# Half of the sample's cached keys transposed by SyncE's transposing transfers instead of by TensorE

**Trace summary.** The page is one execution under the profiler, slowest core; times in us unless marked ns, Lnnn a source line. Parts: engine busy times, 40 slices in busy tenths (PEclk is TensorE's granted clock), DMA queues, the critical chain, the costliest instruction groups (busy, mean ns, idle before and its releaser), DMA issues.

```text
span 2028.8 us, 31206 instructions; the slowest of 8 cores (2014.6 to 2028.8 us)
## 1 busy us (share of the span) xinstructions
PE 1880.6 (93%) x11792; PEld 920.2 (45%) x11792; DVE 865.0 (43%) x1499; ACT 644.8 (32%) x1170; POOL 128.1 (6%) x187
## 2 busy tenths in 40 slices
PE   5799878898999999999989999999899999999996
PEld 2344344454344454544444444455443444444444
DVE  2454534454424133142256766554542513224136
ACT  2565644565421210101121222356542110110115
POOL 2000000001101010000100000000111000000000
PEclk8899878999999999999998999999999999999999
DMA  9754332634557282342142000533555623023004
GB/s 178 154 127 96 77 75 33 104 64 73 84 93 98 45 120 36 58 71 32 13 84 31 1 2 17 94 53 63 84 83 94 94 43 63 1 32 63 1 1 168
DMA packets 114334, 136.92 MB, mean 67 GB/s; under 512 B 8261, under 2 KB 78125, under 8 KB 114157
## 3 DMA queue, kind: packets, MB, share of 16 engines
q0 software_dynamic: 90640, 99.76, 32.7%
q1 hardware_dynamic: 21597, 32.96, 5.9%
q10 hardware_dynamic: 1952, 2.21, 0.4%
HBM read 212.66 MB, written 14.58 MB: 112 GB/s over the span
## 4 chain that ended last, share of the span: by engine, by line
PE 84%; ACT 5%; DVE 4%; DMA 3%; issue 3%; SPq 1%; POOL 0%; DVEq 0%; ACTq 0%; POOLq 0%
PE pb L702 68%; PE pb L1194 7%; PE pb L1219 3%; DMA slots<-w_up 2%; ACT hA L1441 2%; PE pb L1133 2%; DVE hA L1890 1%; SPq L486 1%; DMA W<-ck 1%; PE pb L935 1%; PE pb L1032 1%; PE pb L806 1%; PE pb L1153 0%; DMA hA<-x_p 0%; PE pb L1123 0%
## 5 line engine op out<-in xcount | busy, mean ns | idle before, releaser
L702 PE MATMUL pb<-hA,slots 128*128 128x512 bf16 x3904 | 876.4, 384 | 18.7 <-DVE hA L1890 6.7
L702 PEld LDWEIGHTS pb<-hA,slots 128*128 128x128 bf16 x3904 | 380.5, 99 | 480.6 <-issue 49.2
L2173 DVE TENSOR_TENSOR W<-W,pb 128x512 bf16<-128x512 f32 x168 | 115.5, 688 | 493.1 <-PE pb L702 379.9
L1703 ACT ACTIVATE W<-pb 128x512 f32<-128x512 f32 x168 | 100.3, 597 | 694.3 <-PE pb L702 585.1
L702 PE MATMUL pb<-W,slots 128*128 128x512 bf16 x1120 | 244.9, 379 | 4.2 <-DVE W L2249 3.4
L2194 DVE TENSOR_TENSOR xT<-xT,pb 128x512 f32<-128x512 f32 x256 | 172.2, 686 | 111.8 <-PE pb L702 75.1
L1890 DVE SCALAR_TENSOR_TENSOR hA<-xT,prm,W 128x512 bf16<-128x512 f32 x192 | 131.6, 745 | 89.5 <-ACT W L1462 89.5
L702 PEld LDWEIGHTS pb<-W,slots 128*128 128x128 bf16 x1120 | 108.6, 98 | 134.8 <-issue 6.1
L1194 PE MATMUL pb<-hA,slots 128*128 128x512 bf16 x576 | 143.8, 376 | 0.0
L1905 DVE TENSOR_TENSOR xT<-xT,pb 128x512 f32<-128x512 f32 x128 | 84.7, 684 | 78.8 <-PE pb L702 78.7
L702 PE MATMUL pb<-slots 128*128 128x512 bf16 x512 | 115.4, 385 | 0.0
(11 more groups left out here) (289 smaller groups left out, 1660.2 us busy)
## 6 DMA issues: line engine op xcount, KB each, us to landing
W<-ck POOLq DMA_DIRECT2D x32, 512.0 KB, 5.3
W<-cv POOLq DMA_DIRECT2D x32, 512.0 KB, 6.5
slots<-w_gate POOLq DMA_DIRECT2D x12, 768.0 KB, 10.2
slots<-w_up POOLq DMA_DIRECT2D x12, 768.0 KB, 13.7
slots<-w_down POOLq DMA_DIRECT2D x6, 1536.0 KB, 21.1
W<-W SPq DMA_DIRECT2D x96, 67.5 KB, 2.8
slots<-w_in_odd POOLq DMA_DIRECT2D x10, 512.0 KB, 9.3
slots<-wq_x POOLq DMA_DIRECT2D x8, 512.0 KB, 9.8
```

The source lines that it names most:

```text
L702: inst = p.e.matmul(out, lhsT=l, rhs=r, start=start and i == 0, stop=stop and i == n - 1)
L1703: p.e.activation(out=silu_buf(p), in_=bk(("g", l, f, t))[:, :], func=AF.Silu).then_inc(*T.tick("a_silu", (l, f, t), frees=("g", l, f, t)))
L2173: p.e.tensor_tensor(out=act[:, f - g_first(g), t, :], in0=silu_buf(p), in1=bk(("u", l, f, t))[:, :], op=ALU.mult).then_inc(*T.tick("v_act" ...
```

**Old kernel.**

| what | value |
|---|---|
| median of 3 runs | 2029.74 us (2028.14 to 2151.36) |
| the profiled execution: time, span of its slowest core | 2030.43 us, 2028.8 us |
| spans of the 8 cores | 2014.6 to 2028.8 us |
| mean granted TensorE clock of the cores | 0.959 to 0.962 |
| busy: TensorE, VectorE, ScalarE, GpSimd | 1880.6, 865.0, 644.8, 128.1 us |
| chain that ended last: TensorE, ScalarE, VectorE, DMA | 84%, 5%, 4%, 3% |
| DMA: bytes moved by the core, mean rate | 136.92 MB, 67 GB/s |

**Task.**

```python
def _cross_attn(h, k, v, wq, wo):
    n, t, _ = h.shape
    q = (h @ wq).reshape(n, t, X_HEADS, X_HEAD_DIM)              # 4 heads of 256
    s = jnp.einsum('nthd,nmhd->nhtm', q, k).astype(jnp.float32) * (X_HEAD_DIM ** -0.5)
    a = jax.nn.softmax(s, axis=-1).astype(v.dtype)
    o = jnp.einsum('nhtm,nmhd->nthd', a, v).reshape(n, t, D_MODEL)
    return o @ wo

def _trunk(x, mem_k, mem_v, hist_a, hist_b, hist_d, pos0, W):
    ...
        h = _rmsnorm(x, W['norm_x'][layer])
        x = x + _cross_attn(h, mem_k[layer], mem_v[layer], W['wq_x'][layer], W['wo_x'][layer])
        h = _rmsnorm(x, W['norm_ffn'][layer])
        x = x + _swiglu(h, W['w_gate'][layer], W['w_up'][layer], W['w_down'][layer])
    ...
```

**Patch.** For each of the 32 pairs of layer and sample token, TensorE transposes positions 0 to 127 only, into one PSUM bank, and ScalarE copies it as before. Positions 128 to 255 go straight from `KV` to `KTs` by a transposing transfer (128 x 1024 bf16, 256 KB) that SyncE issues. It waits for the keys and, as VectorE's copy did, for the scores of the token before. VectorE's copy is gone. The scores wait for the transfer (`d_skt`) where they waited for VectorE, and GpSimd's reloading of a key buffer waits for the transfer besides TensorE.

```diff
@@ sp_prog @@
                 p.wait_ge("a_tok", key)
                 e.dma_start(out=dst, in_=tok[i % 2][0:n, :]).then_inc(*T.land("d_otok%d" % (i % 2), key))
+            sp_skt(p, 0)
             for q in range(8):
...
             p.wait_ge("a_tok", "pd")
             e.dma_start(out=o_pd[:, :], in_=toko[0][0:2, :]).then_inc(*T.land("d_otok0", "pd"))
+            sp_skt(p, 1)
             p.wait_ge("m_out", ("a1", S))
...
+        def sp_skt(p, l):
+
+            if l == 0:
+                p.wait_ge("m_conv", (3, 3))
+            else:
+                p.wait_ge("m_out", ("m1", 3, 7))
+            for n in range(NS):
+                p.wait_ge("d_kv%d" % (n % 2), ("k", l, n))
+                if n:
+                    p.wait_ge("m_ss", (l, n - 1))
+                p.e.dma_start_transpose(out=KTs[:, :, 128:256], in_=KV[n % 2][:, 1, :]).then_inc(*T.land("d_skt", (l, n)))
@@ pool_cache @@
             if kind == "k":
                 if n >= 2:
                     p.wait_ge("m_skt", (layer, n - 2))
+                    p.wait_ge("d_skt", (layer, n - 2))
                 src, r = ck, n % 2
             else:
                 if n < 2:
                     p.wait_ge("m_skt", (layer, 14 + n))
+                    p.wait_ge("d_skt", (layer, 14 + n))
...
@@ pe_attn_sample @@
                 p.wait_ge("a_skt", (l, n))
-                p.wait_ge("v_skt", (l, n))
+                p.wait_ge("d_skt", (l, n))
...
-                for mc in range(2):
-                    b = p.bank(("skt", l, n, mc))
-                    for ec in range(8):
-                        i = e.transpose(out=bf(b)[:, ec * 128:(ec + 1) * 128], in_=KV[n % 2][:, mc, ec * 128:(ec + 1) * 128], identity=ident_b[:])
-                    i.then_inc(*T.tick("m_skt", (l, n, mc)))
-                T.tick("m_skt", (l, n), 0)
+                b = p.bank(("skt", l, n))
+                for ec in range(8):
+                    i = e.transpose(out=bf(b)[:, ec * 128:(ec + 1) * 128], in_=KV[n % 2][:, 0, ec * 128:(ec + 1) * 128], identity=ident_b[:])
+                i.then_inc(*T.tick("m_skt", (l, n)))
...
@@ dve_attn_sample @@
             for n in range(NS):
-                if n:
-                    p.wait_ge("m_ss", (l, n - 1))
-                p.wait_ge("m_skt", (l, n, 1))
-                e.tensor_copy(out=KTs[:, :, 128:256], in_=bf(T.bank_of["skt", l, n, 1]).rearrange("p (a t) -> p a t", t=128)).then_inc(
-                    *T.tick("v_skt", (l, n), frees=("skt", l, n, 1)))
                 yield
```

More of the change, by code:

```diff
@@ L60 @@
     "v_const", "v_prm", "v_hist", "v_h", "v_ht", "v_add", "v_zh", "v_za", "v_sconv", "v_lnt", "v_lny", "v_pool", "v_pooled", "v_zbh",
-    "v_max", "v_rec", "v_pn", "v_qm", "v_skt", "v_smax", "v_spn", "v_pm", "v_act", "v_vst", "v_vn", "v_vt", "v_vb", "v_yg", "v_sg", "v_gd",
+    "v_max", "v_rec", "v_pn", "v_qm", "v_smax", "v_spn", "v_pm", "v_act", "v_vst", "v_vn", "v_vt", "v_vb", "v_yg", "v_sg", "v_gd",
     "v_dc", "v_dy", "v_ys", "v_y", "v_kt1", "v_vp1",
@@ L151 @@
     matmul = transpose = activation = tensor_tensor = tensor_scalar = scalar_tensor_tensor = tensor_copy = op
-    memset = affine_select = iota = reciprocal = tensor_reduce = bn_stats = bn_aggr = dma_start = op
+    memset = affine_select = iota = reciprocal = tensor_reduce = bn_stats = bn_aggr = dma_start = dma_start_transpose = op
 class Real:
@@ L162, in __init__ @@
         self.dma_start = e.dma_start
+        if "sp" in names:
+            self.dma_start_transpose = e.dma_start_transpose
         if "pe" in names:
@@ L1671, in act_attn_sample @@
                     p.wait_ge("m_ss", (l, n - 1))
-                p.wait_ge("m_skt", (l, n, 0))
-                e.activation(out=KTs[:, :, 0:128], in_=bf(T.bank_of["skt", l, n, 0]).rearrange("p (a t) -> p a t", t=128), func=AF.Copy).then_inc(
-                    *T.tick("a_skt", (l, n), frees=("skt", l, n, 0)))
+                p.wait_ge("m_skt", (l, n))
+                e.activation(out=KTs[:, :, 0:128], in_=bf(T.bank_of["skt", l, n]).rearrange("p (a t) -> p a t", t=128), func=AF.Copy).then_inc(
+                    *T.tick("a_skt", (l, n), frees=("skt", l, n)))
                 yield
```

**Estimate beforehand.** The prediction took TensorE to bound layer 0's key steps. From 2030 us it took 16 us for transposes saved and put back 10 us for overrun short steps and late key loads, giving 2024 us, range 2011 to 2110 us.

**After the run.** New time over old: 1.0103, so slower.

The changed kernel is slower: 2051.73 us against 2029.17 us of before, a ratio of 1.0103 with a 95% interval of 1.0084 to 1.0121, which is about 21 us. The forecast was 2024 us, 6 us faster.

A forecast was written before the change was run, and what follows sets the result against it.

The forecast's parts named there:

- the likeliest class: Whole kernel: time within 2% of before, chance 0.62; faster by over 2% had 0.02, slower by over 2% 0.36.
- TensorE is the bound, and 8 fewer transposes save 16 us at most: Layer 0's key steps: TensorE busy 107.78 of 112 us; dropping 8 of 16 transposes saves 0.5 us in each of 32 steps.
- VectorE's copies would bring nothing: Key steps: VectorE's 32 copies go, but it is busy 52.92 of 112 us and off the chain, so no gain.
- The transfer takes 5 to 7 us, twice a plain one: Transposing transfer in key steps: twice a plain one's 2.7 us or a little more, with DMA engines 43% busy.
- That fits into most steps and overruns the short ones by about 1 us: Transfer against steps of 5.2 to 8.8 us: short ones overrun by about 1 us.
- 10 us are put back: Allowance for overrun short steps and late key loads together: 10 us of the 16 us saving.
- The key buffers come free later and the next load has little slack: GpSimd's key loads: buffer free some 5 us later, leaving a 5.3 us load little slack in two steps of 13.7 us.
- The strongest way to the other side: Key steps: a transposing transfer of 12 us makes every step 12, not some 8 us, about 2140 us; no separate chance.
- The plain 256 KB transfer with 2.7 us as the yardstick: Basis for the transfer estimate: a plain transfer of the same size from SyncE's queue lands in 2.7 us.

**Why the prediction was wrong.**

The changed kernel took 1.0103 times the time of before, 21 us more, where 6 us less were forecast. The measured time lies in the stated range of 2011 to 2110 us and in the likeliest class, within 2%, but the direction was wrong, and part of the range was there for a path that did not occur. The main cause is that the scores of a token wait on TensorE for the transposing transfer, which may start only when the scores of the token before have freed the one buffer: TensorE stood 18.4 to 38.7 us for it, 27.5 us on the mean of the cores, against 14.4 us that it saved. With a second buffer, and so an earlier start, that wait was gone on every core, and the same transfers made the kernel 10 us faster than before (ratio 0.9952) and not 21 us slower.

- *TensorE is the bound, and 8 fewer transposes save 16 us at most.* Right. The transposes of a step took 0.55 us on the chain of waits where they took 1.00, so 0.45 us less each, 14.4 us in 32 steps. That VectorE's copies would bring nothing also held: its busy time fell by 20 us, and without any wait for the transfer, in the run with two buffers, the gain was 10 us, no more than TensorE's saving.
- *The transfer takes 5 to 7 us, twice a plain one.* Right in the middle (6.1 us on the slowest core, 4.7 to 5.5 us on the others), and taken for the whole. The landings ran from 3.1 us to 14.1 us, according to what else the DMA engines had to do: 3.1 us in the middle for those that started over 4 us into a key load (GpSimd's load of 512 KB of keys), 6.8 us for those that started together with one.
- *That fits into most steps and overruns the short ones by about 1 us; for this and the later key loads 10 us are put back.* Here the forecast failed. The mechanism, a wait of the scores for a late landing, was named; its size was not added up from steps, and it measured 27.5 us on the mean of the cores. 12 of 32 steps on the slowest core were overrun (9 on the mean), by 3.2 us on average (38.7 / 12) and 8.6 us at most. The sum took one middle value for the landing and set it against the step. A wait is only ever added, though: a transfer that lands early gives nothing back, and a late one costs its whole excess. Two things that the sum left out made the late ones. First, weight loads: 18.1 of the 27.5 us fell to the second and the last two tokens of a layer, whose transfers shared the DMA engines with the output weights and the feed-forward weights (up to 14.1 us), and the trace before had shown such loads landing in 11.5 us (output weights) and 8.1 to 17.2 us (gate and up weights) there. Second, coupling: a landing that TensorE waits for releases the next transfer (after the scores) and the next key load at once, so that after a late one the next starts together with 512 KB of keys; transfers that started within 2 us of a key load's start hold 8.9 of the other 9.4 us.
- *The key buffers come free later and the next load has little slack.* A small term. With transfers that nothing read, beside the work of before, the kernel was 5 us slower and TensorE waited 4.7 to 8.6 us for keys, 2.6 to 5.5 us before. In the changed kernel TensorE never waited for keys; it came later to them.
- *The strongest way to the other side: every transfer so slow that each step lasts 12 us, 2140 us.* The right direction by a wrong path. No such uniform slowness appeared; the loss came from a third of the steps or fewer (8 to 12 of 32 on the eight cores).
- *The plain 256 KB transfer with 2.7 us as the yardstick.* It moved larger pieces and met fewer loads. A plain transfer in the place of the transposing one (which leaves the transposition out) gave a ratio to before of 0.9964 in 2 KB pieces and of 1.0058 in 256-byte pieces. Compared at the same point of another load, the small pieces cost 0.6 us beside no other load (2.91 against 2.31 us), 1.8 us when starting with a key load (6.86 against 5.04) and 4.5 us beside the output weights (12.99 against 8.54), and the transposing 0.4 us at most. What separates the forecast's transfer from the yardstick is thus the load that it starts beside first, the small pieces next, and hardly the transposing.

The metric made it worse: it takes the slowest core, and the cores that before lay within 14 us of each other now lie within 35 us. Core 0 itself grew by 35.2 us (2016.1 to 2051.3) from the one profiled execution to the other, of which 38.7 - 14.4 = 24.3 us are the wait less the saving. The other 11 us go with TensorE's clock, described below: in the two stretches of the sample's keys (340 to 530 and 1320 to 1500 us) the mean granted clock of this core fell from 0.97 and 0.99 to 0.91 and 0.94. TensorE worked there for 41.8 us at the lower level and for 14.9 us before; at half speed the 26.9 us more hold about 13 us of extra time, an estimate. On the mean of the cores the terms close less well: the wait less the saving (13.1 us), less the waits for keys that are gone (3.9 us), and the clock by the same estimate (7.6 us) make 16.8 us, where the spans grew by 11.4 us.

The Trainium skill, "Advanced Engine Details and Errata", section "X-Bar Transpose (TRN2)", says that transposing transfers are as fast as regular ones. The traces agree, for plain transfers in the same 256-byte pieces that start at the same point of another load: 3.1 us transposing and 2.9 us plain at the shortest, 6.77 and 6.86 us in the middle when starting with a key load.

**What to carry to other kernels.**

An operation moved from a busy engine to a transfer is cheap only if the transfer can start early: ask what it waits for and who waits for it, and if both are neighbouring steps of the same loop, give it a second buffer before counting the saving. Where a transfer must land within a step, compare its longest landings beside the loads of that stretch with the shortest step, not the medians with each other. Look also at what else the event that starts it sets off: here one landing released the next transfer and the next load, which then shared the DMA engines from their start. Estimate from a transfer with pieces of the same size that starts beside the same loads, and not only of the same total.

**What the runs showed of the hardware.**

**A transfer's landing depends first on when it starts within another load.** A transposing transfer of 256 KB within SBUF landed in 3.1 us in the middle when it started over 4 us into a key load of 512 KB, in 4.05 us at 2 to 4 us into it, in 6.2 us at 0.3 to 2 us and in 6.8 us when it started together with the load (all eight cores of the changed kernel, 54, 69, 39 and 48 transfers).

**Small pieces cost more in company.** A plain 256 KB transfer within SBUF has a shortest landing of 2.3 us in 2 KB pieces and 2.9 us in 256-byte pieces, a difference of 0.6 us; started together with a key load the two landed in 5.04 and 6.86 us in the middle, and beside the output weights in 8.54 and 12.99 us. The profile's page counts 8773 packets under 512 bytes in the run with 2 KB pieces and 41541 in the run with 256-byte pieces (8261 before), so a transfer of small pieces is about a thousand packets. The Trainium skill, "DMA: Bandwidth & Descriptors", section "Queues, rings and completion order", says that each DMA engine takes turns between its queues packet by packet; that the landing grew with the number of packets fits this, but no run shows the taking of turns itself. The Trainium skill, "DMA: Bandwidth & Descriptors", section "Why small descriptors are slow (HBM only)", says that transfers from SBUF to SBUF do not suffer the penalty of small pieces; here they did, by the numbers above, and the measurement decides.

**A long wait costs again afterwards.** The windows of core 0 of the changed kernel around the last transfer of layer 0 (TensorE's busy us, granted clock, DMA share, GB/s):

```profile
470.00:484.00 14.00, 10.37 (x78) 1.00 0.75 104
484.00:498.00 14.00, 5.31 (x29) 0.78 1.19 132
498.00:503.00 5.00, 5.00 (x29) 0.58 0.67 108
503.00:508.00 5.00, 4.95 (x24) 1.00 0.55 104
```

TensorE worked for 5.3 of the 14 us up to 498 us, and stood idle for 8.6 us of them ahead of the scores. In the next 5 us it was busy throughout at a mean clock of 0.58, mostly the lower level of 1.2 GHz, and only then at 2.4 GHz again. The matmuls of the scores took 0.61 us there (at 497.92) and 0.33 us at a clock of 1.00 (at 412.28 and 429.16). By these rows the 5 us held about 5 x (1 - 0.58) = 2.1 us of extra time, an estimate, on top of the wait.
